# Gated delta rule: systems and first inverse level by chunk, convolutions in two parts, taps and silu of the second head pair moved

### What is the reference?

```python
qkv = jax.nn.silu(conv_fn(jnp.concatenate([q, k, v], axis=-1), conv_w))   # 3x3 taps, depthwise
q = l2_normalize(to_heads(q, DN_HEADS)) * (DN_HEAD_DIM ** -0.5)
k = l2_normalize(to_heads(k, DN_HEADS))
...
decay = jnp.where(incl, jnp.exp(jnp.where(incl, diff, 0.0)), 0.0)
kk = jnp.einsum('bhntd,bhnsd->bhnts', kn, kn).astype(jnp.float32)
a_mat = jnp.where(strict, bn[..., :, None] * kk * decay, 0.0) + jnp.eye(DN_CHUNK)
sol = lax.linalg.triangular_solve(a_mat, rhs, left_side=True, lower=True, unit_diagonal=True)
...
def step(state, inp):
    w_c, u_c, qk_c, qd_c, kd_c, gt_c = inp
    v_new = u_c - jnp.einsum('bhtd,bhde->bhte', w_c, state)
    o = jnp.einsum('bhtd,bhde->bhte', qd_c, state) + jnp.einsum('bhts,bhse->bhte', qk_c, v_new)
    state = gt_c[..., None, None] * state + jnp.einsum('bhtd,bhte->bhde', kd_c, v_new)
    return state, o
```

### What does the change do?

Level 0 of the inverse moves into the loop that builds the systems, one chunk behind; beta is multiplied on VectorE in the product with the decay. In the first pair the six projections go to the first three chunks, two each. The taps are made in two parts (queries and keys, then values), each with its own silu; the first pair's tokens are transposed in two blocks and evicted by ScalarE alone. The second pair's silu moves from the end of the first inverse into its units 27 and 39. Its transpose groups spread over the steps of the state scan, its norm starts a step earlier, and modulation chunks are dealt out anew.

```diff
+        DN_MODS = [[2, 0, 0, 0, 0, 0], [int(u in range(8, 36, 2)) for u in range(NC * LEVELS)],
+                   [(0, 0), (1, 0), (1, 0), (1, 0), (0, 1), (0, 0)]], \
+            [[1] * NC, [int(u in range(8, 40, 2)) for u in range(NC * LEVELS)], [(0, 0)] + [(1, 1)] * 5]
+        DN_FIRST = 4
-        DN_TOK = [(0, 0), (0, 0), (2, 2), (2, 2), (0, 0), (0, 0)]
-        DN_CHAN = [1, 2, 2, 0]
+        DN_TOK = [(0, 1), (1, 1), (1, 1), (1, 1), (1, 0), (0, 0)]
+        SILU_AT = [27, 39]
+        DN_CHAN = [0, 2, 2, 1]
...
@@ pe_dn
+            if p == 0:
+                pe.wait_ge(s["dex_ready"], 1)
+            def first_turn(c):
+                b = 4 + c % 2
+                pe.wait_ge(s["al_ready"], NC * LEVELS * p + c + 1)
+                if c >= 2:
+                    pe.wait_ge(s["inv_out"], NC * LEVELS * p + c - 1)
+                for a in range(4):
+                    last = pe.transpose(ps[:, b, a * P:(a + 1) * P], al[c % 2][:, a, :], ident[:, :])
+                last.then_inc(s["inv_ps"], 1)
...
+                if p == 0 and c < 3:
+                    pe_units_between(pe, W, "dnp", DN_UNITS, DU, QZ + 2 + 2 * c, QZ + 3 + 2 * c)
                 pe.wait_ge(s["mr_ready"], NC * p + c + 1)
...
-                if p == 0:
-                    pe_units_between(pe, W, "dnp", DN_UNITS, DU, QZ + 2 + c, QZ + 3 + c)
+                if p == 0 and c < 3:
+                    pe_units_between(pe, W, "dnp", DN_UNITS, DU, QZ + 3 + 2 * c, QZ + 4 + 2 * c)
                 pe_mods(pe, W, DN_MODS[p][0][c], False)
+                if c:
+                    first_turn(c - 1)
...
@@ act_dn
                 act_mods(a, DN_MODS[p][1][u], u == NC * LEVELS - 1)
+                if p == 0 and u in SILU_AT:
+                    silu_part(a, 1, SILU_AT.index(u))
             if p == 0:
-                a.wait_ge(s["taps_done"], 2)
-                a.activation(CQ[1], CQ[1], ACT.Silu)
-                a.activation(CKV[1], CKV[1], ACT.Silu).then_inc(s["conv_done"], 1)
...
@@ act_dn_first
-            for u in range(QZ):
+            for u in range(QZ - 1):
                 act_dn_unit(a, 1, u)
...
+            silu_part(a, 0, 0)
+            a.wait_ge(s["tok_ps"], 1)
+            for n in range(5):
+                last = a.activation(flat[:, n * BANK:(n + 1) * BANK], ps[:, n, :], ACT.Copy)
+            last.then_inc(s["tok_out"], 1)
+            act_dn_unit(a, 1, QZ - 1)
+            act_mods(a, DN_FIRST, False)
+            silu_part(a, 0, 1)
+            a.wait_ge(s["tok_ps"], 2)
...
@@ pool_dn
+            def system_masks(c):
+                g.wait_ge(s["sys_out"], NC * p + c + 1)
+                if c >= 2:
+                    g.wait_ge(s["inv_ps"], U0 + c - 1)
+                    g.wait_ge(s["inv_out"], U0 + c - 1)
+                level_mask(c)
+                if c >= NCC:
+                    for d in range(2):
+                        w = dA[:, c - NCC, 2 * d:2 * d + 2, :]
+                        last = g.tensor_tensor(w, w, bc(cmask[:, d, :], [P, 2, P], 1), ALU.mult)
+                    last.then_inc(s["masked"], 1)
...
                 if c >= 1:
-                    mask_beta(g, ch, p, c - 1)
+                    system_masks(c - 1)
...
@@ dve_dn
+            def level_0(c):
+                v.wait_ge(s["inv_ps"], U0 + c + 1)
+                v.tensor_tensor(XT[:, c], idb, al[c % 2], ALU.subtract)
+                v.tensor_tensor(XI[:, c], idb, ps[:, 4 + c % 2, :].rearrange("p (a x) -> p a x", a=4),
+                                ALU.subtract).then_inc(s["inv_out"], 1)
...
-                    last = v.tensor_tensor(AT[:, c, 2 * d:2 * d + 2, :], kq[:, 0], dec[:, d], ALU.mult)
+                    for h in range(2):
+                        j = 4 * d + hs + h
+                        last = v.scalar_tensor_tensor(out=AT[:, c, 2 * d + h, :], in0=kq[:, 0, h], scalar=bet[:, c, j:j + 1],
+                                                      in1=dec[:, d, h], op0=ALU.mult, op1=ALU.mult)
...
                 last.then_inc(s["sys_out"], 1)
+                if c:
+                    level_0(c - 1)
+                if p == 0 and c >= 3:
+                    for _ in range(2):
+                        next(conv, None)
...
-                    if p == 0 and k >= 4:
+                    if p == 0 and k >= 3:
                         next(norm, None)
```

More of the change, by code:

```diff
@@ L381, in sp_mods @@
             mods["sp"]["done"] = n0 + count
-        MOD_BANK = [6, 7, 6, 6, 7, 6, 7, 6, 7]
         def mod_bank(g):
-            return MOD_BANK[g]
+            return 6 + g % 2
         def pe_mod_chunk(pe, W, n):
@@ L390, in pe_mod_chunk @@
             if k == 0 and g >= 2:
-                pe.wait_ge(s["mod_raw"], g if MOD_BANK[g] == MOD_BANK[g - 1] else g - 1)
+                pe.wait_ge(s["mod_raw"], g - 1)
             sil = msil[0 if g < 3 else 1]
@@ L714, in pe_units_between @@
             for u in range(lo, hi):
-                if name == "dnp" and base and u >= QZ + 2:
+                if name == "dnp" and base and u >= QZ:
                     pe.wait_ge(s[name + "_out"], base + u)
@@ L1007, in dn_bank @@
         def dn_bank(p, u):
[L1008 to L1013, removed]
-        DN_TOK = [(0, 0), (0, 0), (2, 2), (2, 2), (0, 0), (0, 0)]
-        DN_CHAN = [1, 2, 2, 0]
+            return TURN_BANK if p and u >= QZ else 6 + u % 2
+        DN_MODS = [[2, 0, 0, 0, 0, 0], [int(u in range(8, 36, 2)) for u in range(NC * LEVELS)],
+                   [(0, 0), (1, 0), (1, 0), (1, 0), (0, 1), (0, 0)]], \
+            [[1] * NC, [int(u in range(8, 40, 2)) for u in range(NC * LEVELS)], [(0, 0)] + [(1, 1)] * 5]
+        DN_FIRST = 4
+        assert MHEAD + sum(HG_MODS) + DN_FIRST + sum(sum(m[0]) + sum(m[1]) + sum(map(sum, m[2])) for m in DN_MODS) == MGROUPS * KD
+        DN_TOK = [(0, 1), (1, 1), (1, 1), (1, 1), (1, 0), (0, 0)]
+        SILU_AT = [27, 39]
+        DN_CHAN = [0, 2, 2, 1]
         TURN_BANK = 7
@@ L1053, in pe_dn_first @@
             pe_ba(pe)
[L1054 to L1063, removed]
+            pe_units_between(pe, W, "dnp", DN_UNITS, DU, 0, QZ - 1)
+            for n, (src, h, c) in enumerate(tok_blocks(0)):
+                if n in TOK_PARTS:
+                    if n:
+                        last.then_inc(s["tok_ps"], 1)
+                        pe_units_between(pe, W, "dnp", DN_UNITS, DU, QZ - 1, QZ)
+                        pe.wait_ge(s["dnp_out"], DU + QZ)
+                        pe_mods(pe, W, DN_FIRST, False)
+                        pe.wait_ge(s["tok_out"], 1)
+                    pe.wait_ge(s["conv_done"], 1 + TOK_PARTS.index(n))
                 last = pe.transpose(ps[:, TOKB[n // 4], (n % 4) * P:(n % 4 + 1) * P], src[:, h, c * P:(c + 1) * P], ident[:, :])
             last.then_inc(s["tok_ps"], 1)
-            pe_mods(pe, W, DN_FIRST[1], True)
-            pe.wait_ge(s["mod_raw"], mods["pe"]["summed"])
             pe_units_between(pe, W, "dnp", DN_UNITS, DU, QZ, QZ + 2)
@@ L1089, in pe_tok_group @@
             if i == 0:
-                pe.wait_ge(s["conv_done"], 2)
+                pe.wait_ge(s["conv_done"], 3)
                 pe.wait_ge(s["mod_raw"], mods["pe"]["summed"])
@@ L1093, in pe_tok_group @@
                 pe.wait_ge(s["tok_out"], 2 + i)
+            if i == 5:
+                pe.wait_ge(s["conv_done"], 4)
             for n, (src, h, c) in enumerate(tok_blocks(1)[4 * i:4 * i + 4]):
@@ L1135, in pe_dn @@
                 last.then_inc(s["sys_ps"], 1)
-                if p == 0:
-                    pe_units_between(pe, W, "dnp", DN_UNITS, DU, QZ + 2 + c, QZ + 3 + c)
+                if p == 0 and c < 3:
+                    pe_units_between(pe, W, "dnp", DN_UNITS, DU, QZ + 3 + 2 * c, QZ + 4 + 2 * c)
                 pe_mods(pe, W, DN_MODS[p][0][c], False)
+                if c:
+                    first_turn(c - 1)
             W.pay()
+            first_turn(NC - 1)
             if p == 0:
-                pe.wait_ge(s["dex_ready"], 1)
                 pe.wait_ge(s["dnp_out"], 2 * DU)
[L1144 to L1152, removed]
             U0 = NC * LEVELS * p
@@ L1229, in pe_dn @@
                     last.then_inc(s["u_ps"], 1)
-                pe_mods(pe, W, DN_MODS[p][2][k][1], k == NC - 1 and p == 1)
+                pe_mods(pe, W, DN_MODS[p][2][k][1], k == (NC - 1 if p else 4))
                 if p == 0:
@@ L1286, in build @@
         TOKB = [0, 1, 2, 3, 4, 5, 0, 1]
+        TOK_PARTS = [0, 20]
         KSB, UB, AB = [0, 3], [1, 4], [2, 5]
@@ L1313, in act_dn @@
             for c in range(NC):
+                if p == 0 and c < 3:
+                    act_dn_unit(a, 1, QZ + 2 + 2 * c)
                 a.wait_ge(s["sys_ps"], NC * p + c + 1)
@@ L1317, in act_dn @@
                 a.activation(dec.rearrange("p d h x -> p (d h x)"), ps[:, 2 * (c % 2), :], ACT.Exp).then_inc(s["dec_ready"], 1)
-                if p == 0:
-                    act_dn_unit(a, 1, QZ + 2 + c)
+                if p == 0 and c < 3:
+                    act_dn_unit(a, 1, QZ + 3 + 2 * c)
```

(95 more changed lines are left out.)

### What does the profiler show before the change?

One profiled execution on the slowest core, in us unless ns is written; L12 is line 12 of the kernel. 1 busy time (PEld: TensorE's weight loads), 2 busy tenths in 40 slices (PEclk: granted clock), 3 DMA queues, 4 the chain that ended last, 5 costly groups with the idle time before them and its releaser, 6 DMA issues.

```text
span 2996.2 us, 35814 instructions
## 1 busy us (share of the span) xinstructions
PE 2777.2 (93%) x14509; PEld 2062.6 (69%) x14509; DVE 1164.6 (39%) x2137; ACT 613.4 (20%) x1181; POOL 477.2 (16%) x523
## 2 busy tenths in 40 slices
PE   7999988977986899999999887899999999999998
PEld 4677655765753678878878665488864585788843
DVE  2173661663254111111143575466730102667601
ACT  2102021332402111111131254121110121121100
POOL 2152403535511000000010013101100001011100
PEclk9999988998997899999999999999999999999999
DMA  9211252332441999999962100122221320322220
GB/s 368 88 43 43 82 184 86 127 127 99 169 141 57 358 329 323 333 324 326 332 208 62 52 1 1 56 85 85 85 77 49 109 84 15 112 93 85 78 77 28
DMA packets 202879, 403.12 MB, mean 135 GB/s; under 512 B 12882, under 2 KB 100482, under 8 KB 193538
## 3 DMA queue, kind: packets, MB, share of 16 engines
q1 hardware_dynamic: 195554, 375.15, 36.4%
q10 hardware_dynamic: 4896, 17.83, 1.5%
q0 software_dynamic: 2304, 8.39, 0.7%
HBM read 369.88 MB, written 31.46 MB: 134 GB/s over the span
## 4 chain that ended last, share of the span: by engine, by line
PE 69%; issue 20%; DVE 4%; ACT 3%; DMA 2%; POOL 1%; ACTq 0%; SPq 0%; POOLq 0%; DVEq 0%
PE ps L2812 18%; PE ps L704 7%; PE ps L1704 5%; PE ps L2826 5%; PE ps L2420 4%; PE ps L2999 4%; PE ps L2841 4%; PE ps L696 3%; PE ps L1167 2%; PE ps L395 2%; PE ps L1181 2%; PE ps L776 2%; PE ps L2562 2%; DMA ring<-in_w_mod 1%; ACT arena L2613 1%
## 5 line engine op out<-in xcount | busy, mean ns | idle before, releaser
L1991 PEld LDWEIGHTS ps<-arena,ring 128*128 128x128 f32 x2944 | 334.2, 193 | 13.4 <-issue 10.5
L1991 PE MATMUL ps<-arena,ring 128*128 128x128 f32 x2944 | 334.5, 276 | 2.5 <-DMA ring<-in_w_gate 2.5
L2812 PE MATMUL ps<-arena 128*128 128x256 f32 x1056 | 235.3, 379 | 3.1 <-DVE arena L2909 3.1
L2812 PEld LDWEIGHTS ps<-arena 128*128 128x128 f32 x1056 | 200.5, 190 | 31.1 <-DVE arena L2909 3.9
L1704 PE MATMUL ps<-ring,hT 128*128 128x512 f32 x384 | 173.5, 609 | 4.1 <-DVE arena L3055 2.6
L704 PE MATMUL ps<-hT,ring 128*128 128x512 f32 x384 | 171.0, 600 | 2.5 <-ACT bet L1050 1.8
L2812 PE MATMUL ps<-hT,ring 128*128 128x256 f32 x704 | 163.4, 386 | 3.3 <-ACTq L210 3.3
L2009 PE MATMUL ps<-ring,arena 128*128 128x512 f32 x368 | 164.0, 598 | 1.8
L2826 PE MATMUL ps<-ring,arena 128*128 128x512 f32 x352 | 151.5, 593 | 1.3 <-issue 1.3
L2812 PEld LDWEIGHTS ps<-hT,ring 128*128 128x128 f32 x704 | 136.5, 194 | 23.3 <-ACTq L210 4.1
L2841 PE MATMUL ps<-ring,arena 128*128 128x512 f32 x352 | 151.7, 592 | 0.0
(11 more groups left out here) (488 smaller groups left out, 4226.6 us busy)
## 6 DMA issues: line engine op xcount, KB each, us to landing
ring<-in_ada_w SPq DMA_DIRECT2D x48, 1024.0 KB, 4.9
ring<-in_w_gate SPq DMA_DIRECT2D x46, 1024.0 KB, 7.2
ring<-in_w_up SPq DMA_DIRECT2D x46, 1024.0 KB, 5.9
ring<-in_w_down SPq DMA_DIRECT2D x46, 1024.0 KB, 5.5
ring<-in_ffn_w_up SPq DMA_DIRECT2D x44, 1024.0 KB, 5.1
ring<-in_w_mod SPq DMA_DIRECT2D x24, 1024.0 KB, 7.9
ring<-in_ffn_w_down SPq DMA_DIRECT2D x20, 1024.0 KB, 5.0
ring<-in_w_in SPq DMA_DIRECT2D x18, 1024.0 KB, 7.1
```

Source lines behind the costliest of these rows:

```text
L1991: last = pe.matmul(ps[:, t, f * P:(f + 1) * P], w[:, k, f * P:(f + 1) * P], xg[:, 4 * c + k, :], start=(c == 0 and k == 0 and f == 0), sto ...
L2812: last = pe.matmul(ps[:, u % 8, 0:HTOK], a[:, k, :], b[:, k, :], start=(k == 0), stop=(k == KD // 2 - 1))
```

### What were the times without the change?

| | |
|---|---|
| time, median of 3 runs | 2997.39 us (2996.93 to 2998.31) |
| profiled execution, its own time | 2997.95 us |
| its span in the trace | 2996.2 us |
| TensorE busy, share of the span | 2777.2 us, 93% |
| VectorE busy | 1164.6 us, 39% |
| ScalarE busy | 613.4 us, 20% |
| GpSimd busy | 477.2 us, 16% |

### Did it help?

The edit saved 0.52% of the run time.

| | before | after |
|---|---|---|
| time, median | 2997.39 us (2996.93 to 2999.59, 5 runs) | 2982.43 us (2980.55 to 2989.98, 5 runs) |
| ratio of the runs, 95% interval | | 0.9948 (0.9933 to 0.9962) |
| profiled execution: span in the trace | 2996.2 us | 2978.8 us |

The change takes 0.52% off, 15.0 us by the medians and 17.4 us between the two traces. Part 1 of the page after, busy us by engine: GpSimd has 24 instructions fewer, VectorE 21 more.

The account below looks back on a forecast made before the run. No single engine was taken to bind for long; chains through ScalarE, VectorE and GpSimd set the end. Terms -4 +2 -6 -4 +4 -2 -3 +2, and -2 for sums moved, gave some -13 us: 2984 us, between 2973 and 2994.

Parts of the forecast that it names:

- Preparation of the first pair: Before the first pair's systems: early taps bring the norm's squares forward, the root still behind both projections; 4 us off.
- First pair's systems: Six projections fill the first three chunks, the last three run bare; with transposes and masks added, 2 us more.
- Second pair's systems: Systems and first inverse level of the second pair: fused, about 5 us a chunk, 30 to 34 instead of 40; 6 off.
- Last inverse level: First pair: taps no longer before the corrections, 4 us off; modulation sums leave its end, 2 off; silu moved in, 4 back.
- State scan of the first pair: Transpose groups spread out: two four-group steps cost 3 us less each, less some 4 us over all steps; 2 off.
- Output step: First pair, after its state scan: the norm ends earlier, 3 us off.
- Four modulation chunks to the second pair: Four modulation chunks move to the second pair: 2 us more.
- The rival: Ends slower, about 3001 us, if silu and bare chunks each hold the inverse's chain longer than early norm returns; chance 0.07.

### Why was the prediction right, and where its terms were not?

The main cause of the gain is the fusion of level 0 with the systems. With the fusion alone undone the kernel took 2998.47 us, the old time (ratio 1.0002, 0.9989 to 1.0015), so all else in the change together gained nothing. But part of what the fusion gains only makes up for a loss that the change brings along: with the fusion undone and the first pair's projections laid one per chunk again (two modulation chunks, the taps and the silu moved along with them) the kernel took 2991.23 us (0.9979, 0.9970 to 0.9989). Of the 16 us, then, about 7 pay for the projections drawn together, and about 9 come on top of that kernel. The fusion with the projections left one per chunk was not tried.

The forecast was 2984 us between 2973 and 2994; 2982.43 was measured. That the fusion would pay was foreseen; that the sum came so near is in part luck, since its terms missed by up to 4.7 us and the misses partly cancelled. Term by term:

- **Preparation of the first pair, 4 us off because the early taps bring the norm's squares forward: 3.9 us, but not for that reason.** The squares did come earlier (VectorE is through with them at 435.7 instead of 446.5 us), but nothing waited for them: VectorE had 16.01 us to wait for the root, which stands behind two projections on ScalarE, and now has 22.20. What moved is the order on TensorE. Before the change a second set of four modulation chunks, its sums and a wait of 1.85 us for weights stood ahead of these projections; the change takes the set out (four chunks in the preparation instead of eight), and the first projection starts at 441.16 instead of 448.22 us. The forecast priced these four chunks where they went and not where they left. Two waits give part back: 2.05 us for an eviction between the two projections, and 3.54 us instead of 0.65 ahead of the first system, which now waits for the decay factors. No run tried the set alone. Timeline, before and after:

```profile
440.87 3.70 PE L395 MATMUL ps<-ring,gate 128*32 128x512 f32 x32
448.22 5.24 PE L704 MATMUL ps<-hcT,ring 128*128 128x256 f32 x16 [1.85 <-DMA ring<-in_w_in]
...
441.16 3.62 PE L702 MATMUL ps<-hcT,ring 128*128 128x256 f32 x16
```

- **First pair's systems, 2 us more: 0.0, and this hid the two largest moves there.** Unfused, with the projections two per chunk, the stretch took 67.7 us; with them one per chunk, and the taps out of that loop, 58.5 us. Drawing them together (with the taps behind them) thus costs 9.1 us, since the last systems and level 0 run bare, and the fusion takes back 8.2 (67.7 to 59.5). I had counted the stretch as one sum and saw neither.

- **Second pair's systems, 6 us off: 10.7. This term was the most mis-sized, by the length of a chunk.** I took about 5 us a chunk, so 30 to 34 us instead of 40, and entered the smallest gain of that range; the stretch took 29.5. The starts of the systems' last products lie 3.9 us apart on average (674.75 to 694.30 us, five steps). The gain has two parts. With level 0 behind the systems again the stretch took 36.2 us: 6.7 of the 10.7 us are the overlap. With beta back on GpSimd and the fusion kept it took 35.3 us: GpSimd then runs without a gap, at 5.6 us a chunk in the last ones. So with beta on it GpSimd's turn is the limit of the overlapped loop, and shortening that turn is what lets the overlap pay in full; the two losses, 6.7 and 5.8, add up to more than 10.7.

  The trace prices beta: 1.18 us a chunk on GpSimd, against 0.36 us more on VectorE (1.12 us for four products with beta, 0.76 for two without). The Trainium skill ("GPSIMD Engine Reference", section 4.1, Engine selection) puts elementwise products on VectorE and not on GpSimd; the trace agrees with these numbers.

- **Last inverse level, 4 us off for the taps, 2 for the sums of the modulation, 4 back for the silu: together 0.3 us off instead of 2.** Taps and sums out of the end shorten it from 16.0 to 10.6 us (from the last modulation chunk to the scan). The silu costs 4.0 us, as I said, but in one place and not in two: the interval between two modulation chunks, 5.64 us elsewhere, is 9.64 us where the first part falls; the second part, 1.47 us, falls into the last level, where TensorE waits 0.33 us for ScalarE behind it. What failed are the sums: they did not go, they moved. The set at the end of the inverse and the one in the preparation became one in the inverse (0.9 us of TensorE) and one in the state scan. Timeline of the kernel after, table load and silu (L1364, L1366), then the eviction that the corrections wait for:

```profile
593.17 1.28 ACT L1364 ACT_TABLE_LOAD   x1
...
595.43 1.47 ACT L1366 ACTIVATE hT<-hT 128x1536 f32<-128x1536 f32 x1
596.80 0.58 ACT L1336 ACTIVATE arena<-ps 128x512 f32<-128x512 f32 x1
...
597.43 1.85 PE L1187 MATMUL ps<-arena 128*128 128x128 f32 x8 [2.23 <-ACT arena L1336]
```

- **State scan of the first pair, 2 us off (6 for the two steps with four transpose groups, 4 given back by the others): 3.1.** The mechanism is shown: of two kernels with the norm a step later, the one with two steps of four groups again takes 4.5 us longer in the scan than the one with the groups spread out, and such a step takes 8.0 us again. A step with two spread groups takes 5.3 us, so little is given back; one set of modulation sums landed in the fifth step and took part of the gain.

- **Output step, 3 us off by the earlier norm: 5.4, and mostly not by the norm's earlier start.** With the norm a step later alone the output step took 14.3 us instead of 12.8: that start is worth 1.5. The rows show where most of the other 3.9 us lay. Before the change one group of the second pair's channel transposes stood behind the first output and waited 3.08 us for the norm, and the 16 products behind it took 3.19 us at a granted clock of 0.54, where the same number took 1.78 us at 1.00 later in the step. In the new order (0, 2, 2, 1 groups behind the four outputs instead of 1, 2, 2, 0) no group stands there. The order was not undone by itself. Timeline, the first group before and after:

```profile
672.50 0.66 PE L1110 MATMUL ps<-ident,ring 128*128 128x128 f32 x4 [3.08 <-DVE ring L1505]
...
664.38 0.60 PE L1110 MATMUL ps<-ident,ring 128*128 128x128 f32 x4
```

- **Four modulation chunks to the second pair, 2 us more: 5.2 in its scan and output.** I had priced the chunks by their busy time alone. Two of the four stand in the scan, at about 1 us of TensorE each. A set of sums (0.9 us) stands there too, which was at the end of the inverse before (the inverse, with the other two chunks in it, still gives 0.6 us back). The last chunk has the last sums right behind it, with a wait of 0.74 us for an eviction, and in the output step after it the granted clock was 0.85 instead of 1.00: 11.1 us for products that take 9.5. With two chunks moved to that pair's systems, scan and output fell from 44.5 to 39.8 us, the systems grew by 0.4 and the inverse by 0.9.

The stretches add up to 18.8 us where I named 13: the gains of the second pair's systems (by 4.7 us), of the output step (2.4) and of the scan (1.1) were set too low, the first pair's systems cost nothing (2.0) and the second inverse gave 0.6, against 1.7 us too much hoped for in the first inverse and 3.2 too little set for the modulation chunks. The medians, 15.0 us apart, lie nearer to the forecast than the two traces.

The rival, that it ends slower if the silu and the bare chunks hold the chain for longer than the early norm gives back, had its condition met: 4.0 and 9.1 us against 1.5. It did not come out slower because the fusion gave back 8.2 us in the same stretch and 6.7 in the second pair.

### What carries over to other kernels?

A chain that runs through three engines with two buffers costs its whole length when it runs by itself (here 4.5 us for two chunks). Put it between the steps of the loop ahead of it (6.7 us in the second pair here), and then shorten the turn of the engine that has the most to do per round (5.8 us here). When two parts of a change act on one stretch, price each alone: a stretch that keeps its length may hold two moves of 8 to 9 us that cancel. Price work where it leaves as well as where it goes. Work laid at the end of a stage was paid here with the wait behind it and with the clock of what followed, and not with its busy time alone.

### What did the runs show of the hardware?

TensorE's granted clock differed with the order of nearly the same work. While level 0 runs alone (four transposes, then a wait of 0.25 or 2.05 us, over 14 us) the granted clock is 0.50, the lower of its two levels, 1.2 GHz; over the second pair's systems it was 0.77 before the change, 0.78 with the fusion undone and 0.95 with it.

VectorE and GpSimd lengthened each other's instructions where both read SBUF in the fused loop. In the timeline of the kernel after, GpSimd's mask takes 1.41 us where none of VectorE's subtractions runs beside it, and 1.87 us where it begins within one. VectorE's subtraction takes 0.94 us where a product of GpSimd is still running as it begins (680.53 to 681.72 us), and 0.68 in the next chunk, where GpSimd is idle as it begins (685.42 us, the mask following at 685.58). VectorE's other subtraction, which reads PSUM for one of its two inputs, takes 0.67 us beside the same mask.

```profile
679.16 1.41 POOL L1416 TENSOR_TENSOR arena<-arena,levm 128x256 f32<-128x256 f32 x2 [2.01 <-DVE arena L1568]
...
680.53 1.19 POOL L1436 TENSOR_TENSOR arena<-cmask,lga 128x256 f32<-128x256 f32 x2
...
681.32 0.94 DVE L1558 TENSOR_TENSOR arena<-ident,arena 128x512 f32<-128x512 f32 x1 [0.39 <-PE ps L1131]
...
681.67 1.87 POOL L1416 TENSOR_TENSOR arena<-arena,levm 128x256 f32<-128x256 f32 x2
...
682.19 0.67 DVE L1559 TENSOR_TENSOR arena<-ident,ps 128x512 f32<-128x512 f32 x1
...
685.42 0.68 DVE L1558 TENSOR_TENSOR arena<-ident,arena 128x512 f32<-128x512 f32 x1
```

The Trainium skill ("SBUF — State Buffer", section Who interferes with whom) states that a VectorE instruction with two SBUF inputs contends with a GpSimd instruction that reads SBUF; these rows agree, with 0.46 us more on GpSimd's mask and 0.26 us more on VectorE's subtraction.
